# Index key, index weights and forget gates in one input tile, and the rotated key spread by a product

## The diff under test

The 32 columns of the index key go to rows 0 to 31 of the tile that held forget gates and index weights, which move to rows 64 and 96. The key's own tile goes. The merged piece is loaded as two DMAs, each half of the columns of an old piece. The key is rotated on 32 rows, and a product with a constant of ones copies it to all four groups of rows, from where VectorE copies it out. The scale of the index weights moves to the copy of their turned form, and the forget gates are first copied to rows 0 to 7. The steps behind are renumbered, and one more branch tile uses the two regular banks.

```diff
-LATE = KT * (NB - 2) + 4
-TILES = [("in", t) for t in range(NIN)]
+LATE = KT * (NB - 2) + 5
+TILES = [("in", t) for t in range(NIN) if t != AKI]
...
+    if TILES[q] == ("in", MISC):
+        return [(("half", AKI), 0, 0, 0), (("half", MISC), 0, 0, 1)]
...
+                        if tile[0] == "half":
+                            halves = lambda ap: ap.rearrange("p (k h n) -> p k h n", k=KT, h=2)
+                            sp.dma_start(halves(raw[:, slot, :])[:, :, c, :],
+                                         halves(stream[l, tile[1]])[:, :, 0, :]).then_inc(raw_loaded[slot], 16)
...
# TensorE, swap(n)
-                    pe.wait_ge(bank_free[t % 2], taken(l, t // 2 + 1))
+                    i = in_no(MISC if t == AKI else t)
+                    pe.wait_ge(bank_free[i % 2], taken(l, i // 2 + 1))
                     if n == 2:
                         pe.wait_ge(roped, upto(l, roped, 1))
...
+                    if t == AKI:
+                        mm(ps[0:IDX, SWAP_BANK[n], 0:T], cst[0:IDX, perm:perm + IDX], proj[0:IDX, MISC, :], start=True,
+                           stop=True).then_inc(swapped, 1)
+                        return
...
# TensorE, index_dots(0)
-                        pe.wait_ge(roped, upto(l, roped, ROPED_EARLY))
+                        pe.wait_ge(ki_spread, upto(l, ki_spread))
...
-                    if l and t < NI:
+                    if l and q < NI:
...
+                    if t == 7:
+                        pe.wait_ge(roped, upto(l, roped, ROPED_EARLY))
+                        mm(ps[:, 3, 0:T], cst[0:IDX, C_REP:C_REP + P], proj[0:IDX, AKI, :], start=True, stop=True).then_inc(ki_turned, 1)
...
# VectorE, rotate(n)
+                    if t == AKI:
+                        k = slice(0, IDX)
+                        V.tensor_tensor(ps[k, b, 0:T], ps[k, b, 0:T], cst[k, sin:sin + T], ALU.mult)
+                        in_order(V.tensor_tensor(scr[k, n % 2, :], proj[k, MISC, :], cst[k, cos:cos + T], ALU.mult))
+                        V.tensor_tensor(proj[k, AKI, :], ps[k, b, 0:T], scr[k, n % 2, :], ALU.add).then_inc(roped, 1)
+                        return
...
                     if t == 7:
                         rotate(2)
+                        dve.wait_ge(ki_turned, upto(l, ki_turned))
+                        V.tensor_copy(proj[:, AKI, :], ps[:, 3, 0:T]).then_inc(ki_spread, 1)
...
+                    if t == 12:
+                        V.tensor_copy(fl8[0:8, 1, :], proj[F_AT:F_AT + 8, MISC, :]).then_inc(f_moved, 1)
```

More of the change, by code:

```diff
@@ L58 @@
 FROW, WROW = 0, 32
+F_AT, W_AT = 64, 96
 PIECE = 1024
@@ L69 @@
 Q_DOWN = Q_UP + 2 * FT
+S_OUT, S_UP, S_DOWN = Q_OUT - 1, Q_UP - 1, Q_DOWN - 1
 DOWN_SPLIT = (8, 7, 7)
@@ L83 @@
         if _b == NB - 1 and _m >= 4:
-            TILES += [("branch", _g // KT, _g % KT) for _g in range(LATE + 3 * (_m - 4), LATE + 3 * (_m - 3))]
+            TILES += [("branch", _g // KT, _g % KT) for _g in range(LATE - 1 + 3 * (_m - 4), LATE - 1 + 3 * (_m - 3))]
         elif _b:
@@ L107, in slot_of, with in_no @@
     return tile[1] if tile[0] == "in" else NIN + KT * tile[1] + tile[2]
-def stream_of(q):
-    return q if q < NIN else NMOD + q
+def in_no(t):
+    return TILES.index(("in", t))
 def gate_no(g):
@@ L125, in piece_at @@
 def piece_at(slot):
-    return slot if slot < NIN else CHUNK0[gate_no(slot - NIN)] // KT
+    return in_no(slot) if slot < NIN else CHUNK0[gate_no(slot - NIN)] // KT
 def parts_of(q):
-    if not NIN <= q < Q_OUT:
-        return [(("piece", q), 0, KT, 0)]
+    if q >= S_OUT:
+        return [(("piece", NMOD + q + 1), 0, KT, 0)]
+    if TILES[q] == ("in", MISC):
+        return [(("half", AKI), 0, 0, 0), (("half", MISC), 0, 0, 1)]
+    if TILES[q][0] == "in":
+        return [(("piece", TILES[q][1]), 0, KT, 0)]
     parts = []
@@ L158 @@
 NPIECE = NMOD + NSPLIT
+NSTEP = NSPLIT - 1
 RING = 4
@@ L320, in encoder @@
         mod_read = signal("mod_read", MOD_PAIRS)
-        hi_ready = signal("hi_ready", NSPLIT)
-        lo_ready = signal("lo_ready", NSPLIT)
-        piece_done = signal("piece_done", NSPLIT + 24)
+        hi_ready = signal("hi_ready", NSTEP)
+        lo_ready = signal("lo_ready", NSTEP)
+        piece_done = signal("piece_done", NSTEP + 24)
         rows_taken = signal("rows_taken", 2)
@@ L342, in encoder @@
         w_turned = signal("w_turned", 1)
+        ki_turned = signal("ki_turned", 1)
+        ki_spread = signal("ki_spread", 1)
+        f_moved = signal("f_moved", 1)
         w_read = signal("w_read", 1)
@@ L394, in encoder @@
         merged_l = signal("merged_l", KT)
-        late_added = signal("late_added", 4)
+        late_added = signal("late_added", 3)
         pads_ready = signal("pads_ready", 2)
@@ L426, in slot_for @@
         def slot_for(l, piece):
-            return (l * NSPLIT + piece) % RING
+            return (l * NSTEP + piece) % RING
         def loaded(l, piece, more=0):
-            at = l * NSPLIT + piece
-            return more + 16 * sum(len(parts_of(n % NSPLIT)) for n in range(at % RING, at + 1, RING))
+            at = l * NSTEP + piece
+            return more + 16 * sum(len(parts_of(n % NSTEP)) for n in range(at % RING, at + 1, RING))
         def mod_pairs(l):
@@ L444, in done @@
                 return q + 1
-            if q >= Q_OUT:
+            if q >= S_OUT:
                 return q + 1 + 24
@@ L449, in split_at @@
         def split_at(n):
-            return [q for q in range(AHEAD, Q_OUT + AHEAD) if max(done(q - RING), 0) == n]
+            return [q for q in range(AHEAD, S_OUT + AHEAD) if max(done(q - RING), 0) == n]
         def branch_bank(n):
@@ L484, in _ @@
             for l in range(DEPTH):
-                def load(pair, slot):
-                    for j in range(2):
-                        sp.dma_start(raw[:, slot + j, :], rounds[l, pair, j]).then_inc(raw_loaded[slot + j], 16)
                 def load_piece(q):
@@ L494, in load_piece @@
                         o = raw[:, slot, c * P:(c + e - a) * P]
-                        if tile[0] == "branch":
+                        if tile[0] == "half":
+                            halves = lambda ap: ap.rearrange("p (k h n) -> p k h n", k=KT, h=2)
+                            sp.dma_start(halves(raw[:, slot, :])[:, :, c, :],
+                                         halves(stream[l, tile[1]])[:, :, 0, :]).then_inc(raw_loaded[slot], 16)
+                        elif tile[0] == "branch":
                             w = stream[l, NMOD + NIN + 4 * KT + 2 * BRANCHES[tile[1]] + tile[2] // 4]
@@ L500, in load_piece @@
                         else:
-                            w = stream[l, stream_of(q) if tile[0] == "piece" else NMOD + NIN + KT * BRANCHES[tile[1]] + tile[2]]
+                            w = stream[l, tile[1] if tile[0] == "piece" else NMOD + NIN + KT * BRANCHES[tile[1]] + tile[2]]
                             sp.dma_start(o, w[:, a * P:e * P]).then_inc(raw_loaded[slot], 16)
@@ L514, in _, with out_rounds @@
                 sp.dma_start(lfp[:], logf_past[l]).then_inc(vecs_loaded, 16)
[L516 to L521, removed]
+                def out_rounds():
+                    with sp.Fori(0, (NSTEP - S_OUT) // 4) as r:
+                        for q in (S_OUT, S_OUT + 2):
+                            sp.wait_ge(lo_ready, upto(l, lo_ready, r * 4 + (q - 2)))
+                            for j in range(2):
+                                slot = slot_for(l, q + j)
+                                sp.dma_start(raw[:, slot, :], rounds[l, r * 2 + (NMOD + q + 1) // 2, j]).then_inc(raw_loaded[slot], 16)
                 def load_mod(n):
@@ L530, in _ @@
                 first_store = piece_at(33) + 6
-                for q in range(RING, Q_OUT):
+                for q in range(RING, S_OUT):
                     if l == 0 or q >= 2 * RING:
@@ L552, in _ @@
                         sp.wait_ge(roped, upto(l, roped))
+                        sp.wait_ge(ki_spread, upto(l, ki_spread))
                         sp.wait_ge(f_ready, upto(l, f_ready))
@@ L562, in _ @@
                         sp.dma_start(o_proj[l, q - first_store], proj[:, t:t + 2, :]).then_inc(proj_stored, 16)
-                split_rounds(Q_OUT // 2, NSPLIT // 2, NMOD)
+                out_rounds()
                 sp.wait_ge(tap_ready, upto(l, tap_ready))
@@ L617, in _ @@
                     q = lows_and_norm(Q_IN + AHEAD, 1, ((3, 0, 1), (1, 1, 4), (1, 4, KT)))
-                lows(q, Q_UP + AHEAD)
-                q = lows_and_norm(Q_UP + AHEAD, 2, ((2, 0, 3), (1, 3, KT)))
-                lows(q, NSPLIT + (AHEAD if l + 1 < DEPTH else 0))
+                lows(q, S_UP + AHEAD)
+                q = lows_and_norm(S_UP + AHEAD, 2, ((2, 0, 3), (1, 3, KT)))
+                lows(q, NSTEP + (AHEAD if l + 1 < DEPTH else 0))
         @block.tensor
@@ L966, in branch_tile @@
                         pe.wait_ge(ol_ready, upto(l, ol_ready))
-                    elif j - len(BR_BANKS) >= 4:
-                        pe.wait_ge(merged_l, upto(l, merged_l, j - len(BR_BANKS) - 3))
```

(102 more changed lines are left out.)

## What the kernel has to compute

```python
(a_q, a_k, a_v, a_qi, a_ki, a_w, b_u, b_v,
 c_q, c_k, c_v, c_f, d_q, d_k, d_v) = split_cols(h @ w_in)
qi = rope(a_qi.reshape(B, T, IDX_HEADS, IDX_DIM), pos)      # 8 heads of 32
ki = rope(a_ki[:, :, None, :], pos)[:, :, 0, :]             # one head of 32
logf = jax.nn.log_sigmoid(c_f.astype(jnp.float32) + f_bias.astype(jnp.float32))   # 4 columns
...
dots = jnp.einsum('bqhd,bsd->bqhs', qi, ki) * IDX_DIM ** -0.5
score = jnp.einsum('bqh,bqhs->bqs', wi * IDX_HEADS ** -0.5, jax.nn.relu(dots))    # wi: 8 columns
...
gates = jax.nn.sigmoid((h @ w_gate + b_gate).astype(jnp.float32))
merged = gates[:, :, 0] * (branches[0] @ w_branch[0])       # and so on for four branches
```

## Baseline

| what | value |
|---|---|
| time, median of 3 runs | 1137.81 us (1137.68 to 1139.74) |
| the profiled execution | 1138.62 us, span 1136.8 us |
| TensorE busy | 1100.3 us, 97% of the span, granted clock 0.995 |
| ScalarE, VectorE busy | 595.8 us, 536.5 us |
| GpSimd busy | 692.6 us |
| 600 to 620 us, TensorE / GpSimd | 20.00 / 18.03 us busy |
| 620 to 640 us, TensorE / GpSimd | 19.94 / 9.54 us busy |
| DMA, share of its 16 engines | 54.2% |

### One profiled run, no edit

How to read it: one execution, slowest core, us unless ns; L and a number is a source line. 1 busy time by engine, 2 the same in 40 slices (tenths; PEclk the granted TensorE clock), 3 DMA queues, 4 the chain that set the end, 5 groups by cost and what they waited for, 6 DMA issues and landing times.

```text
span 1136.8 us, 22999 instructions
## 1 busy us (share of the span) xinstructions
PE 1100.3 (97%) x8300; PEld 1002.5 (88%) x8300; DVE 536.5 (47%) x1303; ACT 595.8 (52%) x1095; POOL 692.6 (61%) x310
## 2 busy tenths in 40 slices
PE   5799999999999999999999999999999999999996
PEld 0787888788899899999999788888899989999996
DVE  2547523446267754442246562345535775444212
ACT  1555534445446665565456444454554676556542
POOL 0455434455467787777878554445556778777782
PEclk9899999999999999999999999999999999999999
DMA  9855646757554354444566555484544435445452
GB/s 359 331 180 202 220 173 230 253 179 268 205 187 165 109 190 163 157 175 151 187 211 250 198 211 213 162 283 162 184 126 138 162 110 193 166 151 180 151 186 80
DMA packets 82111, 216.01 MB, mean 190 GB/s; under 512 B 9241, under 2 KB 29281, under 8 KB 81777
## 3 DMA queue, kind: packets, MB, share of 16 engines
q1 hardware_dynamic: 82032, 214.93, 54.2%
HBM read 209.85 MB, written 5.05 MB: 189 GB/s over the span
## 4 chain that ended last, share of the span: by engine, by line
PE 70%; issue 13%; POOL 9%; DMA 2%; DVE 2%; ACT 2%; SPq 1%; POOLq 0%; DVEq 0%; ACTq 0%
PE ps L680 13%; PE ps L682 13%; PE ps L681 13%; POOL wlo L581 9%; PE ps L706 8%; PE ps L707 7%; PE ps L708 7%; DMA raw<-stream 2%; PE ps L636 2%; SPq L477 1%; POOL ol L599 1%; PE ps L630 1%; ACT whi L1169 1%; DVE work L1629 0%; PE ps L851 0%
## 5 line engine op out<-in xcount | busy, mean ns | idle before, releaser
L581 POOL TENSOR_TENSOR wlo<-raw,whi 128x1024 fp32r<-128x1024 f32 x282 | 674.6, 2397 | 424.9 <-ACT whi L1169 318.6
L706 PE MATMUL ps<-hh,whi 128*128 128x288 f32 x864 | 264.0, 306 | 1.4 <-POOL wlo L581 0.7
L1169 ACT ACTIVATE whi<-raw 128x1024 fp32r<-128x1024 f32 x204 | 213.2, 1052 | 85.0 <-PE ps L682 43.4
L707 PE MATMUL ps<-hl,whi 128*128 128x288 f32 x864 | 256.1, 296 | 0.0
L708 PE MATMUL ps<-hh,wlo 128*128 128x288 f32 x864 | 255.5, 296 | 0.0
L680 PE MATMUL ps<-oh,whi 128*128 128x290 f32 (+1 forms) x816 | 244.2, 299 | 4.9 <-POOL wlo L581 2.5
L682 PE MATMUL ps<-oh,wlo 128*128 128x290 f32 (+1 forms) x816 | 242.8, 298 | 0.0
L681 PE MATMUL ps<-ol,whi 128*128 128x290 f32 (+1 forms) x816 | 242.1, 297 | 0.0
L706 PEld LDWEIGHTS ps<-hh,whi 128*128 128x128 f32 x864 | 162.7, 188 | 39.0 <-issue 34.7
L707 PEld LDWEIGHTS ps<-hl,whi 128*128 128x128 f32 x864 | 163.0, 189 | 0.1
L708 PEld LDWEIGHTS ps<-hh,wlo 128*128 128x128 f32 x864 | 162.8, 188 | 0.0
(11 more groups left out here) (256 smaller groups left out, 1595.9 us busy)
## 6 DMA issues: line engine op xcount, KB each, us to landing
raw<-stream SPq DMA_DIRECT2D x232, 512.0 KB, 4.3
mraw<-stream SPq DMA_DIRECT2D x40, 1024.0 KB
raw<-stream SPq DMA_DIRECT2D x88, 128.0 KB, 5.0
raw<-stream SPq DMA_DIRECT2D x24, 384.0 KB, 5.2
first<-mod_first SPq DMA_DIRECT2D x16, 512.0 KB, 10.9
raw<-stream SPq DMA_DIRECT2D x24, 256.0 KB, 5.4
o_proj<-proj SPq DMA_DIRECT2D x12, 288.0 KB
kvk<-keys_t SPq DMA_DIRECT2D x6, 512.0 KB, 4.3
```

The lines of the kernel that those rows point to most:

```text
L581: nc.gpsimd.tensor_tensor(wlo[:, slot, :], raw[:, slot, :], whi[:, slot, :].bitcast(F32), ALU.subtract).then_inc(lo_ready, 1)
L706: mm(out, whi[:, slot, w], high, start=(i == 0), stop=False)
L707: mm(out, whi[:, slot, w], low, start=False, stop=False)
L1169: A(whi[:, slot, :], raw[:, slot, :], ACT.Copy).then_inc(hi_ready, 1)
```

## Expected

TensorE was taken to set the pace in the input stage. Layer 0's 2.4 us and layer 1's 0.9 us, after added product and waits, sum to 3.3 us off 1137.8: 1134.5 us, between 1131.8 and 1137.2.

## Timing with the edit

The kernel needs nearly the same time, 0.2% less.

| | before | after |
|---|---|---|
| time, median of 12 runs each, taken in the same rounds | 1139.86 us (1137.68 to 1142.28) | 1137.28 us (1135.85 to 1139.25) |
| span of the profiled execution | 1136.8 us | 1135.3 us |
| TensorE busy | 1100.3 us | 1096.9 us |
| GpSimd busy | 692.6 us | 687.7 us |
| mean granted clock, profiled execution | 0.995 | 0.986 |

The ratio of the two is 0.998, 95% interval 0.9971 to 0.9989: the change takes off 2.6 us, by the interval 1.3 to 3.3 us. The 12 runs of the kernel before have a median 2 us above the three shown first, so the two columns are compared with each other and not with 1137.81. The two profiled executions took 1138.62 and 1137.30 us, so a pair of traces shows a smaller gain than the 12 runs do.

The account below looks back on a forecast made before the run.

Parts of the forecast that it names:

- 0.9 were to be gained: Layer 1's part of the forecast sum, 2.4 + 0.9 = 3.3 us; its input stage was put at 0.3 to 1.4 us.
- The tile's worth of 3.2 us per layer: Input stage, TensorE: removing one tile of 24 matmuls saves about 3.2 us per layer, 6.4 us for two.
- The added product: TensorE, input stage: one added fp32 spread product of 288 columns, 0.49 us, 1.0 us for both layers.
- The wait of 0.3 us: Layer 0: the spread product stalls 0.3 us behind tile 7, for the third rotation ending at 66.59 us.
- Layer 0 was to gain 2.4 us: Layer 0, input stage: tile less added product less stall, 3.2 - 0.5 - 0.3 = 2.4 us gained.
- The wait of the third swap in layer 1: Layer 1: swap behind input number 5 stalls about 1.9 us for the first rotation, ended by VectorE at 609.5 us.
- the unfavourable case: Rotations fall worse beside GpSimd in both layers, holding the spread product 2 us more each: 1138.5 us; slower 0.06.
- The wait at the spread product in layer 1: Layer 1: behind tile 7, ending near 614.0 us, the product waits for the third rotation, ending at 614.7 us.
- the gain of 0.3 to 1.4 us there: Layer 1: tile 8 starts 0.3 us earlier; up to 1.4 us gained where scores start from tile 7's end.
- Halved loads beside the path: Input loads: halved loads with smaller packets, like the key and gate copies, lie beside the path.

## Afterwards

### Why the prediction missed the time by a little, and what was right and wrong in it

**The main cause of the measured outcome.** Removing an input tile from a layer shortens TensorE's work, but in layer 1 it also takes away the tile that hid VectorE's first rotation. The third rotary swap then waited 3.9 us for it, and TensorE ran at half its clock from the end of that wait until about 613.0 us, some 5.5 us, which cost 2.4 us more. The forecast had this wait at 1.9 us and no term for the clock. With that rotation put ahead of VectorE's fifth scaling, and all of the change kept, the kernel took 1132.62 us, 0.994 of the kernel before (0.9928 to 0.9952), where the change alone gave 0.998 (0.9971 to 0.9989). That is 4.6 us by the medians. In the two traces the wait and the clock together cost 6.2 us, more than twice the 2.6 us that the change brought.

**The forecast: 1134.5 us, a gain of 3.3 us, faster more likely than not.** Measured were 1137.28 us and a gain of 2.6 us (1.3 to 3.3 by the interval) against the kernel before in the same rounds, 1139.86 us. The time lies 0.1 us above the range that ended at 1137.2. Two things make up the 2.8 us between forecast and time: the kernel before itself measured 2.05 us more in the longer set of runs, and the gain was 0.7 us short. The small error of the gain is luck in part: it hides two larger ones of opposite sign. In the traces, whose spans are only 1.5 us apart, layer 0 gained 4.0 us where 2.4 were forecast, and everything behind it lost 2.5 us where 0.9 were to be gained.

**The tile's worth of 3.2 us per layer: right.** In layer 0, where nothing new is waited for before it, tile 7 is taken 3.15 us earlier (66.42 to 63.27 us). The added product, put at 0.5 us, took 0.68 us up to the next tile's start. The wait of 0.3 us that was forecast before it in layer 0 was smaller: the third rotation ended at 63.28 us, and TensorE's matmuls paused for 0.09 us.

**Layer 0 was to gain 2.4 us: too little.** The two traces are 3.98 us apart when layer 1 begins (the last residual addition on VectorE starts at 586.39 us before and at 582.41 us after). Behind the input stage the lead was 2.7 us (the first products of the D branch with `d_keep` start at 144.36 and 141.62 us), close to the 2.4 forecast, and the rest came later, in the last attention: before, TensorE waited 0.76 us for ScalarE's copy of the turned values, until 260.06 us, and after it did not.

TensorE's waits for that copy, both layers together (total, times, longest), in the kernel before and, in the second fence, after:

```profile
PE ps L851 <- ACT vt L1265: 1.6, 2, 0.9
```

```profile
PE ps L869 <- ACT vt L1287: 0.2, 1, 0.2
```

So 1.4 us in two places, one in each layer, went that no term of the sum had. What made those waits vanish was not tried.

**The wait of the third swap in layer 1: right in place and cause, but half as long as it turned out.** 1.9 us was the forecast, 3.9 us the measurement. The step that failed is the end of the first rotation, which was read off the trace of before as if it would keep its length. Its middle step took 0.45 us there and 2.29 us in the kernel after, and that is nearly the whole of the 2.0 us by which the wait was too short. Here is the step in the kernel before, then GpSimd's work around it:

```profile
608.59 0.45 DVE L1715 TENSOR_TENSOR scr<-proj,cst 128x288 f32<-128x288 f32 x1
608.00 0.70 POOL L599 TENSOR_TENSOR hl<-work,hh 128x288 fp32r<-128x288 f32 x1
608.65 2.65 POOL L581 TENSOR_TENSOR wlo<-raw,whi 128x1024 fp32r<-128x1024 f32 x1
```

and GpSimd's instruction that was running when the step began, at 604.60 us, in the kernel after:

```profile
604.23 2.35 POOL L594 TENSOR_TENSOR wlo<-raw,whi 128x1024 fp32r<-128x1024 f32 x1
```

GpSimd had no pause around the step in either kernel; what differs is how much was left of the instruction that was running at the step's start. In the kernel before 0.10 us was left (it ended at 608.69), in the kernel after 1.98 us (it ended at 606.58), and the step ended 0.35 and 0.32 us behind that end. The five traces have 70 such middle steps. All 26 that began while GpSimd ran ended 0.31 to 0.35 us after the running instruction did, and the 44 others took 0.43 to 0.46 us. So the length of the step could have been worked out from GpSimd's place, and not from a typical duration. The forecast knew that this step stretches, and used it only for the unfavourable case. With the third swap moved one tile earlier in the kernel before, and nothing else changed, the step took 0.68 us, the wait 2.3 us, and the kernel took 1143.88 us, 1.0034 of the time before (1.0023 to 1.0046): the order alone is enough to make a wait.

The Trainium skill's "GPSIMD Engine Reference", section 1 (Specifications), says that GpSimd shares its SBUF interfaces with VectorE and that the two contend when a VectorE instruction has two SBUF inputs. The trace agrees: of the rotation's three steps only the middle one reads two SBUF operands, and it alone stretches, from 0.45 us to as much as 2.70 us, while the other two stay at 0.45 to 0.47 us.

**The clock: missing from the forecast.** After the 3.9 us wait the two-pass swap took 1.13 us instead of 0.49, the turning of the index weights 1.15 instead of 0.69, and the matmuls started 0.24 us apart instead of 0.13, which is 1.2 instead of 2.4 GHz. The granted clock of 603 to 609 us was 1.00 before and 0.77 after, and that of 609 to 615 us 0.66 after:

```profile
603.00:609.00 6.00, 6.00 (x42) 5.57 (x41) 3.12 (x11) 3.42 (x8) 5.21 (x6) 1.00 0.80 307
609.00:615.00 6.00, 6.00 (x45) 5.57 (x44) 5.67 (x11) 2.58 (x4) 6.00 (x3) 1.00 0.31 94
```

```profile
603.00:609.00 6.00, 2.10 (x9) 0.98 (x8) 5.29 (x8) 2.24 (x5) 6.00 (x4) 0.77 0.35 113
609.00:615.00 6.00, 6.00 (x31) 5.66 (x31) 2.30 (x7) 0.31 (x1) 0.09 (x1) 0.66 0.35 115
```

These are the busy times by stretch, before and then after (TensorE, its weight loads, VectorE, ScalarE, GpSimd; then granted clock, DMA share, GB/s). The clock fell in every trace that had a wait at this swap: 3.9 us (the change), 3.7 us (the change with one load) and 2.3 us (the kernel before with the swap moved); it did not fall there in the two traces without one. Only these five executions were traced, so how often the clock falls in the other runs is not shown.

The Trainium skill's "TensorE: Matmul & The Clock Gate", section "HAM oscillation — how this bites in real kernels", says that a wait of TensorE can drop it to half its clock, so that the work behind the wait begins slow. The trace agrees, with 0.24 us between matmuls behind the wait and 0.13 us later.

**The wait at the spread product in layer 1, 0.7 us, and the gain of 0.3 to 1.4 us there: wrong.** The third rotation ended at 611.4 us and TensorE asked for it at 614.6 us. The forecast had taken its end, 614.7 us, as fixed by VectorE's chain; but the whole of layer 1 began 4.0 us earlier, VectorE had waited for TensorE in the kernel before (0.20 us for the index weights, until 612.31 us), and the third rotation's middle step fell beside an idle GpSimd and took 0.44 us instead of 1.23. The layer lost instead: the lead of 3.98 us at its beginning was 1.01 us at the start of the index scores (622.59 to 621.58 us).

**Halved loads beside the path: right.** With the merged tile loaded by one DMA the kernel took 0.9982 of the time before (0.9972 to 0.9992), against 0.998 for the change as it is.

**The unfavourable case, 1138.5 us by slower rotations: the right mechanism in the wrong place.** The rotations did fall worse in layer 1, but they held the swap and not the spread product, and the larger worth of layer 0 paid for it.

### What to carry to other kernels

A tile of matmuls that seems to be only work may also be the cover of a neighbour's chain. Before taking it out, follow the dependent work that moved up behind the piece in front of it, with the duration that each step will have where it now falls (here: what is left of the neighbour engine's running instruction, plus 0.3 us) and not the one it had, and add what a fallen clock costs if TensorE waits. When a wait appears, look for idle time on the slower engine just before it: VectorE stood idle for 1.49 and 1.40 us before the last two scalings, and moving three of its instructions ahead of them gave back 4.6 us, more than the 2.6 us of the change itself.

### What the runs showed of the hardware that was not expected

- A wait of only 2.3 us on TensorE, between 2.4 GHz stretches, was followed by matmuls 0.24 us apart (1.2 GHz), and one of 3.9 us by the same. In the trace of the 3.9 us wait the half clock cost 2.4 us on top.
- Two halved loads of 256 KB with 256-byte packets kept the issuing queue for 10.33 us, while four whole loads of 512 KB took 3.70 us to issue. It cost nothing at that place: TensorE's first tile started at 35.78 us with the halved loads and at 35.82 us with one whole load.
- An fp32 product on VectorE of two SBUF operands, 288 columns, takes 0.45 us alone. Begun while GpSimd's subtraction runs, it ended 0.31 to 0.35 us after that subtraction did, in all 26 cases, and so took 0.45 to 2.70 us.
